# Stick-breaking of the samples and the first 48 items placed beside the first pass's projections

## What was changed

The samples and the memory tokens' jobs are spread among units 1 to 4 of the first pass, items 0 to 47 among units 5 to 7; the halo and items 48 to 107 go with retention, and the last 212 with the dense stages. The first pass's units are cut into 12 jobs each, and all its PSUM jobs use the three banks of ring `d`. Some buffers are placed anew: the memory weights use the slots of two of the second pass's weights, which are loaded later; each engine's function now takes a job number `j`. The core of the diff:

```diff
-RINGS = {"a": (0, 1, 2, 3, 4, 5, 6, 7), "z": (0, 2), "o": (4,), "d": (5, 6, 7), "d3": (5, 6, 7, 0, 1, 2, 3, 4)}
+RINGS = {"z": (0, 2), "o": (4,), "d": (5, 6, 7), "d3": (5, 6, 7, 0, 1, 2, 3, 4)}
-ITEMS_IN_RETENTION = 60
+SEGMENTS = (0, 48, 108)
...
-    MW = {(0, 0): pa([128, 8, 512], BF16), (0, 1): pa([128, 8, 512], BF16), (1, 0): WIN[5], (1, 1): WIN[4]}
+    MW = {(0, 0): WIN[1], (0, 1): WIN[2], (1, 0): WIN[1], (1, 1): WIN[2]}
...
+    def first_work(lo, hi):
+        return [(8, ("p1", u, j)) for u in range(lo, hi) for j in range(12)]
+
+    def sample_tokens():
         out = [("own",)]
         for m in range(-2, 8):
             out += [("smp", m, 0), ("gap", 0.8), ("smp", m, 1), ("gap", 0.8)]
+        return out
+
+    def halo_tokens():
+        out = []
         for r in range(2):
             for stage in range(5):
                 out += [("hal", r, stage), ("gap", 1.2 if stage in (0, 3) else 0.8)]
-        return out + [("sb",)] + item_tokens(0, ITEMS_IN_RETENTION)
+        return out
+
+    def segment_tokens(n):
+        return [("sb", n)] + item_tokens(SEGMENTS[n], SEGMENTS[n + 1])
 
     FIRST = 4
-    PLAN = [("init",)]
-    for u in range(8):
-        PLAN += [("p1", u)] + ([("m1",)] if u == 0 else [])
-    PLAN += [("memp",)]
+    PLAN = [("init",)] + [w for _, w in first_work(0, 1)] + [("m1",)]
+    memory_work = [(5, ("mp", j)) for j in range(12)]
+    work = first_work(1, 4) + [w for p in zip(first_work(4, 5), memory_work) for w in p]
+    PLAN += list(spread(work, sample_tokens())) + [("smp_end",)]
+    PLAN += list(spread(first_work(5, 8), segment_tokens(0)))
     work = list(retention_work())
-    PLAN += [w for _, w in work[0:FIRST]] + [("f2",)] + list(spread(work[FIRST:], retention_tokens())) + [("fb",)]
-    k0 = ITEMS_IN_RETENTION
+    PLAN += [w for _, w in work[0:FIRST]] + [("f2",)] + list(spread(work[FIRST:], halo_tokens() + segment_tokens(1))) + [("fb",)]
+    k0 = SEGMENTS[2]
...
-        def project_first(u):
+        def project_first(u, j):
             x8 = X8[u % 2]
-            for i in range(4):
-                b = claim("a", "sk", u, i)
...
+            if j < 4:
+                b = claim("d", "sk", u, j)
...
 # GpSimd's DMA queue
+        def project_first(u, j):
+            if j == 11 and u < 6:
                 load_x8(u + 2)
-            if u == 0:
+            if j == 11 and u == 0:
+                pool.dma_start(out=C16[:, :], in_=cb16).then_inc(*dma_mark("c16"))
+                load_ck(0)
+                load_cv(0)
+            if j == 11 and u == 1:
                 pool.dma_start(out=MEMT[:, :, :], in_=memt).then_inc(*dma_mark("memt"))
-                pool.dma_start(out=C16[:, :], in_=cb16).then_inc(*dma_mark("c16"))
-            if u in (1, 2):
-                pool.dma_start(out=MW[0, u - 1][:, :, :], in_=WD["w_k"][u - 1].rearrange("p (k n) -> p k n", k=8)).then_inc(*dma_mark("mw0%d" % (u - 1)))
-            if u in (3, 4, 5):
-                load_win((1, 2, 0)[u - 3])
-            if u == 6:
-                for cbk in range(2):
-                    pool.wait_ge(*full(*(("sk", 7, 3), ("sq", 7, 1))[cbk]))
-                    pool.dma_start(out=MW[1, cbk][:, :, :], in_=WD["w_v"][cbk].rearrange("p (k n) -> p k n", k=8)).then_inc(*dma_mark("mw1%d" % cbk))
+            if j == 11 and u in (1, 2):
+                load_memory_weights(0, u - 1)
+
+        def memp(j):
+            if j in (9, 11):
+                cbk = (j - 9) // 2
+                pool.wait_ge(*full("mv", cbk, 1))
+                load_win(1 + cbk)
+            if j in (3, 7):
+                pool.wait_ge(*full("mk", j))
+                load_memory_weights(1, j // 4)
+
+        def sample_end():
+            pool.wait_ge(*full("os", 3))
+            load_win(0)
```

More of the change, by code:

```diff
@@ L216, in build_program @@
     SGS, SQS = [pa([128, 512], BF16) for _ in range(2)], [pa([128, 4, 256], BF16) for _ in range(2)]
-    MW = {(0, 0): pa([128, 8, 512], BF16), (0, 1): pa([128, 8, 512], BF16), (1, 0): WIN[5], (1, 1): WIN[4]}
-    MEMT, MKS, MVS = pa([128, 8, 256], BF16), pa([128, 8, 256], BF16), pa([128, 2, D], BF16)
-    STGM = [pa([128, 512], F32) for _ in range(2)]
+    MW = {(0, 0): WIN[1], (0, 1): WIN[2], (1, 0): WIN[1], (1, 1): WIN[2]}
+    MEMT, MKS = pa([128, 8, 256], BF16), pa([128, 8, 256], BF16)
+    MVS = MKS[:, :, :].rearrange("p a b -> p (a b)").rearrange("p (a b) -> p a b", a=2)
+    SPO, ATO = pa([128, 512], BF16), pa([128, 512], BF16)
+    assert pa.at <= SB_AT
+    STGM = [piece(ARENA_BYTES - 4096 + 2048 * i, [128, 512], F32) for i in range(2)]
+    CK, CV = piece(a_w3 + 16384, [128, 2048], BF16), piece(a_w3 + 20480, [128, 16, 128], BF16)
     pa = Place(a_own)
@@ L326, in build_program @@
     ITEMS = [it for s in range(4) for it in sb_items(s)]
+    BEFORE_HALO = ITEMS[SEGMENTS[1] - 1]
+    assert BEFORE_HALO["last"] and SEGMENTS[1] % 2 == 0
     for n, it in enumerate(ITEMS):
@@ L505, in tokens_by @@
             ins.then_inc(*full_mark(*job))
-        def project_first(u):
+        def project_first(u, j):
             x8 = X8[u % 2]
-            for i in range(4):
-                b = claim("a", "sk", u, i)
-                if i == 0 and u == 0:
+            if j < 4:
+                b = claim("d", "sk", u, j)
+                if j == 0 and u == 0:
                     pe.wait_ge(*after("win5h"))
                     pe.wait_ge(*after("x8h"))
-                if i == 0 and u:
+                if j == 0 and u:
                     pe.wait_ge(*x_loaded(u))
                 for kc in range(8):
-                    if i == u == 0 and kc == 4:
+                    if j == u == 0 and kc == 4:
                         pe.wait_ge(*after("win5"))
[L519 to L522, removed]
-            if u == 0:
-                pe.wait_ge(*after("win4"))
-            for half in range(2):
-                b = claim("a", "sq", u, half)
+                        pe.wait_ge(*x_loaded(0))
+                    ins = pe.matmul(PS[:, b, :], WIN[5][:, kc, j * 128:(j + 1) * 128], x8[:, kc, :], start=kc == 0, stop=kc == 7)
+                ins.then_inc(*full_mark("sk", u, j))
+            elif j < 6:
+                half = j - 4
+                b = claim("d", "sq", u, half)
+                if half == 0:
+                    pe.wait_ge(*after("xo", u))
+                    if u == 0:
+                        pe.wait_ge(*after("win4"))
                 for cc in range(2):
@@ L531, in project_first @@
                 ins.then_inc(*full_mark("sq", u, half))
[L532 to L540, removed]
+            elif j < 8:
+                i = j - 6
+                if u == 0 and i == 0:
+                    pe.wait_ge(*after("win3"))
+                tokens_by("d", WIN[3], lambda kc: XO[:, kc, i * 128:(i + 1) * 128], ("g", 2 * u + i))
+            else:
+                i = j - 8
+                if u == 0 and i == 0:
+                    pe.wait_ge(*after("win6"))
+                tokens_by("d", WIN[6], lambda kc: x8[:, kc, i * 128:(i + 1) * 128], ("sv", u, i))
+                if i == 3:
+                    alias("pe_end", "p1", u)
         def mixed_first():
@@ L550, in mixed_first @@
             for cb, nm in ((6, "msv"), (3, "mrg")):
-                tokens_by("a", WIN[cb], lambda kc: XMT[:, kc, :], (nm,), NM)
-        def memp():
-            pe.wait_ge(*after("memt"))
-            for cbk in range(2):
-                pe.wait_ge(*after("mw0%d" % cbk))
[L557 to L563, removed]
-                pe.wait_ge(*after("mw1%d" % cbk))
-                for mc in range(2):
-                    tokens_by("a", MW[1, cbk], lambda kc: MEMT[:, kc, mc * 128:(mc + 1) * 128], ("mv", cbk, mc))
-            alias("pe_end", "memp")
+                tokens_by("d", WIN[cb], lambda kc: XMT[:, kc, :], (nm,), NM)
+        def memp(j):
+            if j == 0:
+                pe.wait_ge(*after("memt"))
+            cbk = j // 4 if j < 8 else (j - 8) // 2
+            if j in (0, 4):
+                pe.wait_ge(*after("mw0%d" % cbk))
+            if j in (8, 10):
+                pe.wait_ge(*after("mw1%d" % cbk))
+            if j < 8:
+                b, fc = claim("d", "mk", j), j % 4
+                for kc in range(8):
+                    ins = pe.matmul(PS[:, b, 0:256], MW[0, cbk][:, kc, fc * 128:(fc + 1) * 128], MEMT[:, kc, :], start=kc == 0, stop=kc == 7)
+                ins.then_inc(*full_mark("mk", j))
+            else:
+                mc = j % 2
+                tokens_by("d", MW[1, cbk], lambda kc: MEMT[:, kc, mc * 128:(mc + 1) * 128], ("mv", cbk, mc))
         def project_second(u, j):
@@ L831, in scores @@
             c, q0, blk = it["c"], it["q0"], it["blk"]
+            if it["first"] and c == 0:
+                pe.wait_ge(*after("vs", 2 * it["s"] + 1, 3))
             pe.wait_ge(*after("sqt%d" % c, it["s"]))
@@ L840, in scores, with sb @@
             ins.then_inc(*mark("z_full", *it["job"]))
-        def sb():
-            for it in ITEMS[0:2]:
+        def sb(n):
```

(135 more changed lines are left out.)

93 lines of the change are left out of this document (40 added, 53 removed).

## The program it belongs to

```python
def stick_breaking_block(q, k, v, q_pos, k_pos):
    z = jnp.einsum('bhqd,bhkd->bhqk', q, k).astype(jnp.float32) * (SB_DH ** -0.5)
    valid = k_pos[None, :] < q_pos[:, None]
    log_fail = jnp.where(valid, jax.nn.log_sigmoid(-z), 0.0)
    after = lax.cumsum(log_fail, axis=3, reverse=True) - log_fail
    a = jnp.where(valid, jnp.exp(jax.nn.log_sigmoid(z) + after), 0.0)
    return jnp.einsum('bhqk,bhkd->bhqd', a, v.astype(jnp.float32)).astype(v.dtype)

def trunk_layer(...):
    rq, rk, rv, rg, sq, sk, sv = jnp.split(x @ w_in, IN_SPLITS, axis=-1)
    ...  # rope
    ro, ret_state = retention(rq, rk, rv, ret_s0, min(CHUNK, t))
    ro = ro * lax.rsqrt(jnp.mean(jnp.square(ro), -1, keepdims=True) + RMS_EPS)
    ro = merge_heads(ro) * jax.nn.silu(rg)
    so = merge_heads(stick_breaking_attention(sq, k_all, v_all, pos))
    x = layer_norm(DN_ALPHA * x + jnp.concatenate([ro, so], axis=-1) @ w_o, ln1_g, ln1_b)
    x = layer_norm(DN_ALPHA * x + memory_attention(x, mem_k, mem_v, w_q_mem, w_o_mem), ln2_g, ln2_b)
    f, conv_state = conv_ffn(x, conv_past, w_up, conv_w, conv_b, w_down)
    return layer_norm(DN_ALPHA * x + f, ln3_g, ln3_b), ...

# in reference(): mk = split_heads(mem_prompt @ w_k_mem[l], MEM_HEADS), mv likewise
```

## Baseline

| quantity | before |
|---|---|
| device time, three runs | 2381.62, 2474.31 (median), 2487.5 us |
| the profiled execution: time / span of the slowest core | 2373.2 / 2371.7 us |
| granted TensorE clock, eight cores | 0.888 to 0.897 |
| TensorE (PE) busy | 1875.0 us, 79% of the span |
| ScalarE (ACT) busy | 1429.3 us, 60% |
| VectorE (DVE) busy | 1357.2 us, 57% |
| chain of waits, shares | PE 44%, DVE 16%, ACT 15%, issue 14%, DMA 8% |

### Profiler output for the unedited kernel

The page is one execution under the profiler, slowest core; times in us unless marked ns, Lnnn a source line. Parts: engine busy times, 40 slices in busy tenths (PEclk is TensorE's granted clock), DMA queues, the critical chain, the costliest instruction groups (busy, mean ns, idle before and its releaser), DMA issues.

```text
span 2371.7 us, 39245 instructions; the slowest of 8 cores (2359.6 to 2371.7 us)
## 1 busy us (share of the span) xinstructions
PE 1875.0 (79%) x10676; PEld 853.4 (36%) x10676; DVE 1357.2 (57%) x2885; ACT 1429.3 (60%) x2296; POOL 216.0 (9%) x224
## 2 busy tenths in 40 slices
PE   5998686788876787779878778887877888866795
PEld 2554344344333233333333333333333333323342
DVE  2332565465565445776767455564745555574686
ACT  1222343265665576687875768897677989834462
POOL 1000000000000000111110001111000111100131
PEclk9999787699897688899998899999889999988897
DMA  9898461011113463456354211212321121241342
GB/s 153 204 207 227 113 118 47 16 42 40 40 40 79 134 136 72 101 134 141 77 138 137 99 39 65 81 54 81 125 98 45 46 89 54 81 147 67 109 142 80
DMA packets 60816, 230.82 MB, mean 97 GB/s; under 512 B 7152, under 2 KB 25152, under 8 KB 43584
## 3 DMA queue, kind: packets, MB, share of 16 engines
q0 software_dynamic: 18704, 87.41, 18.6%
q1 hardware_dynamic: 37552, 138.79, 16.8%
q10 hardware_dynamic: 4352, 2.10, 0.3%
HBM read 223.79 MB, written 59.64 MB: 120 GB/s over the span
## 4 chain that ended last, share of the span: by engine, by line
PE 44%; DVE 16%; ACT 15%; issue 14%; DMA 8%; DVEq 1%; ACTq 1%; POOL 0%; SPq 0%; POOLq 0%
PE PS L893 9%; PE PS L504 7%; PE PS L991 5%; ACT ARENA L1176 5%; PE PS L885 4%; PE PS L852 3%; ACT ARENA L1172 3%; PE PS L836 3%; PE PS L856 3%; DMA xur<-ARENA 2%; PE PS L871 2%; DMA ARENA<-w_in 2%; ACT ARENA L1341 1%; DVE ARENA L1708 1%; ACT ARENA L1033 1%
## 5 line engine op out<-in xcount | busy, mean ns | idle before, releaser
L893 PE MATMUL PS<-ARENA 128*128 128x512 bf16 (+1 forms) x2080 | 438.5, 364 | 48.1 <-DVE ARENA L1778 29.4
L1172 ACT ACTIVATE ARENA<-PS 128x1024 f32<-128x1024 f32 (+4 forms) x333 | 299.8, 900 | 173.7 <-PE PS L839 102.2
L1270 ACT ACTIVATE ARENA<-PS 128x1024 bf16<-128x1024 f32 (+3 forms) x320 | 287.6, 899 | 69.2 <-PE PS L856 62.4
L1176 ACT ACTIVATE ARENA<-ARENA 128x1024 bf16<-128x1024 f32 (+4 forms) x333 | 310.8, 933 | 1.3
L504 PE MATMUL PS<-ARENA 128*128 128x512 bf16 (+1 forms) x1096 | 275.8, 408 | 29.0 <-DVE ARENA L1366 11.0
L893 PEld LDWEIGHTS PS<-ARENA 128*128 128x128 bf16 x2080 | 189.3, 102 | 270.3 <-issue 100.0
L1678 DVE TENSOR_TENSOR ARENA<-ARENA 128x1024 bf16<-128x1024 bf16 (+3 forms) x288 | 176.9, 614 | 121.4 <-ACT ARENA L1176 87.3
L836 PE MATMUL PS<-ARENA,KT 64*128 64x512 bf16 (+3 forms) x640 | 160.6, 370 | 63.1 <-ACT ARENA L1270 62.5
L991 PE MATMUL PS<-ARENA 128*128 128x512 bf16 (+1 forms) x748 | 182.0, 395 | 29.3 <-DVE ARENA L1814 29.3
L1331 ACT ACTIVATE ARENA<-PS,CONVP 128x512 f32<-128x512 f32 (+1 forms) x220 | 151.4, 699 | 87.3 <-PE PS L893 70.6
L1953 POOL TENSOR_TENSOR ARENA<-ARENA 128x512 f32<-128x512 f32 (+1 forms) x88 | 143.9, 1636 | 583.5 <-DVE ARENA L1803 583.4
(11 more groups left out here) (192 smaller groups left out, 2242.5 us busy)
## 6 DMA issues: line engine op xcount, KB each, us to landing
ARENA<-w_up SPq DMA_DIRECT2D x30, 1024.0 KB, 5.0
ARENA<-lnp POOLq DMA_DIRECT2D x24, 512.0 KB, 6.2
ARENA<-w_dn SPq DMA_DIRECT2D x12, 1024.0 KB, 4.9
ARENA<-w_up POOLq DMA_DIRECT2D x10, 1024.0 KB, 10.8
w_up<-ARENA SPq DMA_DIRECT2D x10, 1024.0 KB, 5.7
xur<-ARENA SPq DMA_DIRECT2D x8, 1024.0 KB, 18.3
ARENA<-xur SPq DMA_DIRECT2D x8, 1024.0 KB, 5.2
ARENA<-xo POOLq DMA_DIRECT2D x16, 512.0 KB, 7.3
```

The costliest lines, as they stand in the source:

```text
L893: ins = pe.matmul(PS[:, b, 0:n], wslot(*wkey)[:, kc, fc * 128:(fc + 1) * 128], XT[:, kc, c0:c0 + n], start=kc == 0, stop=kc == 7)
L1172: act.activation(out=EXPZ_of(z, rows), in_=z, func=AF.Exp, scale=0.125).then_inc(*mark("expz", *key))
L1176: act.activation(out=sp, in_=EXPZ_of(z, rows), func=AF.Ln, bias=1.0, scale=1.0).then_inc(*mark("sp", *key))
L1270: act.activation(out=ATT[it["x"]][:, :, it["q0"]:512], in_=z_of(it), func=AF.Exp, scale=0.125).then_inc(*read_mark("z", *it["job"]))
```

## Measured

The kernel now needs 4.6% more time.

The changed kernel took 2479.27, 2483.47 and 2501.88 us where the kernel before took 2375.93 and 2381.62: ratio 1.046, 95% interval [1.034, 1.058], slower. The medians of all runs, 2492.68 and 2427.97 us, hold executions in which one die had a lower clock; they are not compared here.

What follows compares the result with a forecast made beforehand. No engine alone was taken to bound the kernel: TensorE is busy where its projections stand alone and waits elsewhere. The terms 148 - 85 - 105 = -42 us, against 2373 to 2382 before, gave 2335 us, range 2275 to 2405.

Steps and rivals of the forecast that it cites:

- The first pass grows by 148 us: First pass: with samples, memory tokens and 48 items added, the second pass begins near 410 us instead of 262, +148.
- Units 5 to 7 with 48 items: End of first pass: 112 us of ScalarE and 70 of TensorE for items, 62 of projections; the stretch takes some 155 us.
- Units 1 to 4 with the samples: Early first pass: TensorE needs some 135 us, cache and memory weights share the cast-loading queue; with outputs 170 us.
- The second pass loses 85 us: Second pass: loses the samples' 45 us of TensorE, at the low clock, and runs like its later part, -85 us.
- The dense slots lose 105 us: Dense slots: 48 of 256 items leave, 82 us at 1.7 us an item or 134 at 2.8; taken as 105.
- The rival named for a slower end: First pass: cache loads and three banks' evictions behind exponentials stretch it to 500 us, time 2430; slower by over 2% 0.15.

## Review

### Why the prediction was wrong

The prediction was 2335 us, 42 us faster; the kernel became 4.6% slower, 2479 us at the lowest. The main cause: work was moved out of stages where it was cheap into the one stretch where TensorE had almost no idle time. The first pass grew by 213 us, while the second pass and the dense stages gave back 37 and 68. Of the loss of about 103 us, 40 of the 48 items make 46: with them back beside the dense stages the kernel took 2434 us. The place of three groups of loads beside the samples makes 33.

- **"The first pass grows by 148 us": it grew by 213.** This is the step that failed most, in both its terms.
  - Units 5 to 7 with 48 items: 155 us predicted, 197 measured. The prediction had 62 us of projections and 70 us of items on TensorE, 1.5 us an item, and 23 us on top. Measured, TensorE was busy 166.7 us, 2.2 us an item, at a granted clock of 0.85 where the first pass without items had run at 1.00 (120 to 180 us of the kernel before), and idle for 30 us more. In 22.8 of these it waited for ScalarE's exponentials. The slots of the kernel before had already shown 1.7 us of TensorE an item: 336 us busy with 85 items, 188 in the last slot without. With 40 of the items put back beside the dense stages the stretch took 83 us and the whole kernel 2434 us. An item cost 2.9 us of time there.
  - Units 1 to 4 with the samples: 170 us predicted, 203 measured. TensorE's 135 us were right (139.0 measured); the time of the transfers was not. The prediction priced bytes, and even those wrongly: 16 MB is what the cache holds in its source, while the profile's rows of issues count 512 KB a load, 8 MB. It gave no term to a load's place in its queue or to a chain that waits for each load. The DMA engines were busy 0.76 of that stretch. A key load, 7.6 us to landing as a median, took 27.8 when it was issued behind loads of 1024, 512 and 1024 KB. With 14 of 16 cache loads left out the stretch took 165 us; with all loads kept, but the memory weights, the memory tokens and the first items' queries issued at other times, 162 us at DMA engines 0.84 busy. Of these 41 us the queries are 18 and the samples' own work 22, where leaving the 14 loads out gave that work 42. So order is shown for about half of the cache loads' cost; the cause of the other half stays open.
- **"The second pass loses 85 us": it lost 37.** TensorE's busy time there fell by 35 us, against 45 predicted for the samples. But the prediction also let the idle time shrink, by taking the denser later part as the rate for all. It stayed, 132 us before and 130 after.
- **"The dense slots lose 105 us": they lost 68.** The difference between a slot with items and the last without, 1.7 us an item or 82 us, was the better guide; the prediction moved up toward 2.8 us an item, the price if ScalarE set the pace. TensorE's busy time fell by 81 us and its idle time rose by 13. With 40 items put back the slots took 64 us more again, 1.6 us an item.
- **The rival named for a slower end was right in part.** It had cache loads in a full stretch, and three banks whose evictions queue behind exponentials, stretch the first pass to 500 us and the time to 2430. The first pass ended at 475 us, and the cache loads were a cause. But it had no word for the items' price, the largest part, and its time was 49 us short. Its second half was small: three banks alone in the kernel before cost 0.3%, about 8 us.

The two main causes are separate: the items put back alone gave 2434 us, the loads issued elsewhere alone 2446, both together 2396, which is 83 us below the changed kernel against 46 and 33 alone. The last 1.0% above the kernel before stays, about 23 us. In the kernel with both edits TensorE is still idle for 26 us beside the samples. The three banks may be 8 us of the 23; the memory tokens' keys and values share one buffer now, so that the values' eviction waits for the keys' store (15.9 us on the changed kernel's chain, 8.7 with both edits), and this was not tried alone. How the 23 us divide is not shown.

On the queue: the Trainium skill, "DMA: Bandwidth & Descriptors", section "Two DMAs through the same engine are not ordered", states that within one queue of one DMA engine descriptors start in order. The trace agrees as far as it shows landings: the four loads issued within 1.7 us, the last of them the key load, landed 12.5, 17.2, 25.3 and 27.8 us after their issue, in their order. On the clock: over the crowded stretch the mean granted clock is 0.85, between the levels 0.5 and 1.00 that stand for 1.2 and 2.4 GHz, and TensorE paused in it for 30 us; over the 18 us just before, in which TensorE waited for the queries, it is 0.60; and it is 1.00 from 120 to 180 us of the kernel before, where the projections stood alone and TensorE was busy 58.8 of 60 us. The Trainium skill, "TensorE: Matmul & The Clock Gate", section "What's actually happening", states that the clock follows how busy the array has lately been; by that rule the trace agrees.

### What to carry to other kernels

Idle time is not moved with the work: price a job in each stage by leaving it out there (here 2.9 us an item in the first pass, 2.25 for the same items in the second, 1.6 for wider ones beside the dense stages), and move it only to where it is cheaper. Do not fill a stretch in which the main engine is 98% busy with chains that wait, since they cost their work, their waits and the clock. Issue small loads that a chain needs soon ahead of bulk loads on the same queue (here this and the earlier load of the queries were worth 33 us of 103), and look at each load's time to landing against its median beside counting bytes.

### What the runs showed that I had not expected

Issuing three groups of loads elsewhere, with all bytes kept, took as much off the samples' stretch as leaving out 14 cache loads (41 and 38 us), but not for the same reason. Leaving the loads out ended the samples' work 42 us earlier and left a wait of 21.5 us for the first items' queries; issuing loads elsewhere ended it 22 us earlier and took that wait away. And eight narrow items among units 5 to 7 were cheap: that stretch took 83 us with TensorE busy for 80.3 at a clock of 0.96, where 48 brought 30 us of idle time. So the first pass could take some items, though not 48.
